# Down weights issued by GpSimd on a queue of its own in a two-layer hybrid trunk

### What is the reference?

```python
def hier_moe(hn, w_group, b_group, w_router, b_router, w_gate_e, w_up_e, w_down_e):
    ...
    out = jnp.zeros((n_tok, D), F32)
    for g in range(MOE_GROUPS):                 # 4 groups of 8 experts, D = 1024, d_ff = 256
        hid = (jax.nn.silu(jnp.einsum('nd,edf->nef', t, w_gate_e[g]))
               * jnp.einsum('nd,edf->nef', t, w_up_e[g]))
        hid = hid * combine[:, g, :, None].astype(hid.dtype)
        out = out + jnp.einsum('nef,efd->nd', hid, w_down_e[g]).astype(F32)
    return out.astype(hn.dtype).reshape(Bsz, S, D)
```

### What was edited?

The function `down` and its loop go from the program of SyncE to that of GpSimd, with the same waits. SyncE issues only gate and up rows in the expert stage. On GpSimd the three down parts ahead of the first pass come before the two reciprocal roots of the norm of the expert stage, all the others behind them. The load of the final gain moves ahead of the down loads of the last layer.

```diff
-            def experts(l, u, g, down_ahead=()):
+            def experts(l, u, g):
...
                         sp.dma_start(up_part[i][:, :, :], src).then_inc(up_part_in[i], 16)
-                    for i in range(2):
-                        if (b, i) not in down_ahead:
-                            down(l, u, g, b, i)
...
-                filled(sp, l, JOB[(("xpv", 3), 0)])
-                settle(sp)
-                drained(sp, l, JOB[(("cq", 1), 4)])
-                settle(sp)
-                down(l, before, 0, 0, 0)
-                down(l, before, 0, 0, 1)
-                down(l, before, 0, 1, 1)
-                experts(l, before, 0, down_ahead=[(0, 0), (0, 1), (1, 1)])
-                for i in range(1, PLAIN):
-                    experts(l, before + i, i, down_ahead=[(0, 0)] if i == 1 else [])
+                for i in range(PLAIN):
+                    experts(l, before + i, i)
...
+            def down(l, u, g, b, i):
+
+                if i == 0:
+                    pool.wait_ge(dn_s, u * NB + (b + 1))
+                else:
+                    pool.wait_ge(ds_s, u * (2 * NB) + (2 * b + 2))
+                settle(pool)
+                src = w_down[l, g, b * BE:(b + 1) * BE].rearrange("j (k p) n -> p k j n", p=P)
+                pool.dma_start(drows[2 * b + i][:, :, :], src[:, i]).then_inc(d_in_sem[2 * b + i], 16)
+
+            def downs(l, u, g, ahead=()):
+
+                for b in range(NB):
+                    for i in range(2):
+                        if (b, i) not in ahead:
+                            down(l, u, g, b, i)
...
+                filled(pool, l, JOB[(("xpv", 3), 0)])
+                settle(pool)
+                drained(pool, l, JOB[(("cq", 1), 4)])
+                settle(pool)
+                down(l, before, 0, 0, 0)
+                down(l, before, 0, 0, 1)
+                down(l, before, 0, 1, 1)
                 for t in range(TT):
                     power(l * NORMS + 4 + t, st_[:, 18 + t:19 + t])
-
-            pool.wait_ge(filled_s, (DEPTH - 1) * NJ + JOB[(("router", 1), 0)] + 1)
-            pool.dma_start(fgain, gain_final).then_inc(fin_in, 16)
+                if l == DEPTH - 1:
+                    filled(pool, l, JOB[(("router", 1), 0)])
+                    settle(pool)
+                    pool.dma_start(fgain, gain_final).then_inc(fin_in, 16)
+                downs(l, before, 0, ahead=[(0, 0), (0, 1), (1, 1)])
+                for i in range(1, PLAIN):
+                    downs(l, before + i, i, ahead=[(0, 0)] if i == 1 else [])
+                total = passes(pool, PO, l)
+                with pool.Fori(PLAIN, total) as i:
+                    downs(l, before + i, group_of(PO, i))
+
```

More of the change, by code:

```diff
@@ L511, in drain_inc @@
             ins.then_inc(drained_s[OWNER[job]], 1)
+        PO = mybir.EngineType.Pool
         PE, AC, VE, SP = (mybir.EngineType.PE, mybir.EngineType.Activation, mybir.EngineType.DVE, mybir.EngineType.SP)
@@ L597, in chunk @@
                     halves(rows(w[l], a, a + NCOL))
[L599 to L604, removed]
-                settle(sp)
-                src = w_down[l, g, b * BE:(b + 1) * BE].rearrange("j (k p) n -> p k j n", p=P)
-                sp.dma_start(drows[2 * b + i][:, :, :], src[:, i]).then_inc(d_in_sem[2 * b + i], 16)
-            def experts(l, u, g, down_ahead=()):
+            def experts(l, u, g):
                 for b in range(NB):
@@ L668, in power @@
                 nc.gpsimd.tensor_tensor(r, r, cst[:, C_MH:C_MH + r.shape[1]], ALU.pow).then_inc(rstd_rdy, 1)
+            def down(l, u, g, b, i):
[11 more added lines that the diff above has]
+                            down(l, u, g, b, i)
             pool.wait_ge(cst_in, 16)
             for l in range(DEPTH):
+                before = passes_before(pool, PO, l)
                 pool.wait_ge(prm_in, l * 16 + 16)
```

### Where does the old version spend its time?

One profiled execution on the slowest core, in us unless ns is written; L12 is line 12 of the kernel. 1 busy time (PEld: TensorE's weight loads), 2 busy tenths in 40 slices (PEclk: granted clock), 3 DMA queues, 4 the chain that ended last, 5 costly groups with the idle time before them and its releaser, 6 DMA issues.

```text
span 1571.3 us, 22447 instructions
## 1 busy us (share of the span) xinstructions
PE 1428.7 (91%) x9140; PEld 1044.5 (66%) x9140; DVE 734.7 (47%) x1550; ACT 356.9 (23%) x702; POOL 66.8 (4%) x64
## 2 busy tenths in 40 slices
PE   7999999999999987777699999999999999787684
PEld 5885667899998554334268856588999985444241
DVE  3473446666975341111135734575779743321122
ACT  2221546501111121001122224473011021110010
POOL 0000420000000000000000013200000000000000
PEclk9999999999999998889999999999999999998898
DMA  8443233336641679999963442232464417999996
GB/s 297 159 148 121 107 108 108 107 89 254 225 161 56 267 305 378 419 417 416 395 228 120 148 161 80 81 111 104 158 248 164 170 45 301 368 376 418 415 417 260
DMA packets 115703, 350.00 MB, mean 223 GB/s; under 512 B 11665, under 2 KB 13969, under 8 KB 99217
## 3 DMA queue, kind: packets, MB, share of 16 engines
q1 hardware_dynamic: 114912, 345.95, 57.6%
q0 software_dynamic: 688, 2.62, 0.4%
HBM read 347.50 MB, written 1.05 MB: 222 GB/s over the span
## 4 chain that ended last, share of the span: by engine, by line
PE 47%; issue 15%; DMA 7%; DVE 2%; ACT 0%; SPq 0%; DVEq 0%; POOL 0%; POOLq 0%
PE bank L797 10%; PE bank L748 10%; PE bank L767 9%; DMA ga<-in_w_down_e 6%; PE bank L800 5%; PE bank L1078 2%; PE bank L1107 2%; PE bank L724 2%; DMA wring<-in_w_up_e 1%; PE bank L1150 1%; PE bank L1003 1%; PE bank L914 1%; PE bank L1133 1%; PE bank L990 0%; PE bank L903 0%
## 5 line engine op out<-in xcount | busy, mean ns | idle before, releaser
L767 PE MATMUL bank<-hT,wring 128*128 128x256 f32 x1280 | 281.9, 380 | 0.0
L767 PEld LDWEIGHTS bank<-hT,wring 128*128 128x128 f32 x1280 | 241.3, 190 | 35.9 <-issue 3.3
L748 PE MATMUL bank<-wring,hT 128*128 128x512 f32 (+2 forms) x576 | 217.5, 534 | 0.0
L1107 PE MATMUL bank<-wring,big 128*32 128x256 f32 x2048 | 141.5, 438 | 58.8 <-DMA wring<-in_w_up_e 41.1
L748 PEld LDWEIGHTS bank<-wring,hT 128*128 128x128 f32 x576 | 104.5, 191 | 105.3 <-issue 103.3
L1107 PEld LDWEIGHTS bank<-wring,big 128*32 128x32 f32 x2048 | 71.4, 125 | 127.2 <-DMA wring<-in_w_up_e 45.0
L1946 DVE TENSOR_TENSOR h<-bank,h 128x512 f32<-128x512 f32 x64 | 44.2, 691 | 113.0 <-PE bank L1150 113.0
L1546 DVE SCALAR_TENSOR_TENSOR scr<-bank,prm,scr 128x255 f32<-128x255 f32 (+1 forms) x144 | 62.7, 477 | 58.3 <-ACT scr L1205 55.6
L1078 PE MATMUL bank<-big,xn 128*128 128x256 f32 x256 | 74.6, 454 | 14.8 <-DVE big L1864 14.8
L1939 DVE TENSOR_TENSOR big<-bank,big 128x256 f32<-128x256 f32 x16 | 6.8, 425 | 166.5 <-ACT big L1351 166.5
L1078 PEld LDWEIGHTS bank<-big,xn 128*128 128x128 f32 x256 | 67.3, 335 | 24.4 <-DVE big L1864 19.7
(11 more groups left out here) (299 smaller groups left out, 1951.7 us busy)
## 6 DMA issues: line engine op xcount, KB each, us to landing
wring<-in_w_in SPq DMA_DIRECT2D x68, 1024.0 KB, 7.0
wring<-in_w_gate_e SPq DMA_DIRECT2D x16, 4096.0 KB, 20.2
wring<-in_w_up_e SPq DMA_DIRECT2D x16, 4096.0 KB, 21.2
wring<-in_w_ssd_o SPq DMA_DIRECT2D x16, 1024.0 KB, 6.2
wring<-in_w_ckv SPq DMA_DIRECT2D x16, 1024.0 KB, 7.5
scr<-in_w_down_e SPq DMA_DIRECT2D x8, 2048.0 KB, 28.4
ga<-in_w_down_e SPq DMA_DIRECT2D x8, 2048.0 KB, 30.1
qq<-in_w_down_e SPq DMA_DIRECT2D x8, 2048.0 KB, 25.8
```

Of the source, the lines that this page charges most:

```text
L748: ins = nc.tensor.matmul(bank[bank_of(job)][:, 0:width], src[:, k, t * P:(t + 1) * P], wring[:, SLOT[c], k, 0:width], start=i == 0, stop=i ...
L767: ins = nc.tensor.matmul(bank[bank_of(job)][:, i * SEQ:(i + 1) * SEQ], wring[:, SLOT[c], k, m:m + P], src[:, k, :], start=n == 0, stop=n = ...
L1107: ins = nc.tensor.matmul(bank[b][j * S:(j + 1) * S, i * F:(i + 1) * F], xg[:, k, e:e + S], up_part[i][:, j, k * F:(k + 1) * F], start=k == ...
```

### How long did it take before?

| what | value |
|---|---|
| median of three runs | 1572.61 us (1572.56 to 1574.87) |
| the profiled execution: its own time | 1573.15 us |
| its span | 1571.3 us |
| TensorE busy | 1428.7 us (91%) |
| GpSimd busy | 66.8 us (4%) |
| moved by the queue of SyncE | 345.95 MB |
| moved by the queue of GpSimd | 2.62 MB |
| mean granted TensorE clock | 0.971 |
| expert stage of the first layer | about 522 to 784 us |
| expert stage of the second layer | about 1300 to 1565 us |

### What happened to the run time?

The edit cost 0.79% of the run time.

| | median | range | ratio to before (95% interval) |
|---|---|---|---|
| before | 1573.46 us | 1572.56 to 1574.87 | |
| after | 1585.88 us | 1584.90 to 1587.63 | 1.0079 (1.0062 to 1.0097) |

The account below looks back on a forecast made before the run. The prediction took the middle of an expert stage as DMA-bound and summed 7 - 9.2 - 1 to about 3 us slower per layer, 5 to 6 in all: 1578 us, range 1562 to 1590; chance of slower 0.52.

Parts of the forecast that it names:

- What bounds the stage: Middle of an expert stage: DMA engines full at 419 GB/s, and no new order of issue shortens a pass's 60 us.
- The tail, 9.2 us per layer: End of each layer: up rows land last, leaving 11.1 us behind the last byte in place of 1.92; 9.2 us lost.
- The gain, 7 us per layer: Start of the expert stage: earlier down parts fill idle DMA time at 565 to 569 and 600 to 624 us.
- the 1 us put down to fewer queued loads: When TensorE scatters and gathers, fewer loads are queued: perhaps 1 us more lost per layer.
- nothing was charged for GpSimd's queue: Down parts on GpSimd's queue: 2 MB may take some 20 us, buffers are free longer than that, so no cost.
- The strongest way to the other side: Queues share, down parts lag, up rows don't come last: 7 us per layer stay, about 1559 us; chance of faster 0.26.

### Why was the prediction right, and which term was too small?

The prediction was a sum for each layer: 7 us gained by filling idle DMA time, 9.2 us lost because the up weights would land last, about 1 us lost because fewer loads would be queued, and nothing for the move to GpSimd's queue. That adds up to 3.2 us per layer, 6.4 us in all; the prediction gave 5 to 6 us, and 1578 us. Measured were 12.4 us and 1585.88 us.

The main cause of the slowdown is the tail: in each layer the up weights now land last, which costs 19.7 us in the two layers together, and the idle DMA time that the change fills gives back only 7.3 us. The direction and the tail were forecast. That only 7.3 us come back and not 14 was not, and that is what the second queue does.

**What bounds the stage: held.** The bytes of the middle move at 417 GB/s after and 419 before. No order of issue raised that rate; only holes and the tail moved.

**The tail, 9.2 us per layer: held.** In each layer's last pass the down weights land ahead of the gate and up weights, so the up weights come last, and behind them stand the up products, the hidden tile and the down products. The traces of after have 11.65 and 11.89 us, in the two layers, between the first use of the up weights and the last scatter; before, 1.94 us stood behind the last down part. That is 9.7 and 9.95 us more. With one change to the kernel before, the down weights first in the last pass alone and all on SyncE's queue, the time rose by 17.5 us, 8.7 us per layer. With all on SyncE's queue and the down weights first in every pass but the last one, it fell to 5.7 us below the kernel before.

**The gain, 7 us per layer: held in one queue, halved in two.** The second half's down part of the first pass filled the hole at 565 to 569 us (8 GB/s before, 418 after), and later parts the one at 600 to 624 us (365 before, 415 after). With the early order and everything on SyncE's queue, the last load waited for came 7.2 and 7.5 us sooner in the two layers, counted from the first scatter. In the changed kernel it came only 3.7 and 3.6 us sooner. For the early order in one queue the prediction's terms make 3.2 us per layer; measured were 3.8 us in all (1577.38 us), 1.9 per layer. No run shows the 1 us put down to fewer queued loads; 9.2 less 7 alone would have been nearer.

**The step that missed: nothing was charged for GpSimd's queue.** The same early order cost 3.8 us on SyncE's queue and 12.4 us on GpSimd's: the queue of its own costs 8.6 us, 4.3 us per layer, more than two thirds of the net loss. In the traces 7.4 us of it are gain that is lost again (14.7 us of gain in one queue, 7.3 in two) and 1.1 us a longer tail. (The two were timed in different runs; the kernel before differed by 0.1 us between them.) The prediction looked at how long GpSimd's queue takes to land a transfer, and asked whether down weights might come too late. They came sooner than before: 17.6 to 27.4 us from their issue, by part, against 25.8 to 30.1. The cost falls on the others. While both queues have work they move equal numbers of packets, 384 and 382 at 587 to 598 us, and as the up weights' packets are about 8 KB and the down weights' about 4 KB, the up weights get two thirds of the engines (65.7%) and the down weights a third (35.7%), 418 GB/s together. So a down part not needed for another half pass takes bandwidth from up weights that TensorE waits for: in the first pass's second half it waited 10.92 us for them, against 6.29 us before and 6.27 us with the same early order in one queue. In the second pass the up weights were used 15.05 us after the gate weights, and 9.93 us after them in one queue. TensorE then frees the next buffers late, and a hole opens at 625 to 632 us (255 GB/s; 419 at 624 to 632 us with one queue) and another at 750 to 755 us (277 GB/s; 426 with one queue).

The Trainium skill, page "DMA: Bandwidth & Descriptors", section "Queues, rings and completion order", states that each DMA engine takes turns between the queue rows that have work, a packet at a time. The trace agrees, with its 384 and 382 packets, as the profile counts them, in the same 11 us. The same page's section "Issuing engines are not separate DMA queues" says that transfers started from different engines interleave on the same 16 DMA engines; the 101% that the two shares add up to agree with it.

**How strong sharing is without the early issue.** With GpSimd's queue kept and the down weights asked for only when the up weights of the same half were, the kernel took 1606.04 us, 32.5 us more than the kernel before, which asks for them under the same waits in one queue. The last load waited for came 13.8 us later in the two layers together, and the tail was there as well, 19.2 us. So the change is a costly queue (+32.5 us by itself) of which the earlier issue gives back 20 us, and the parts don't simply add: what early issue is worth depends on the queue.

**The strongest way to the other side** was that sharing would let the down weights lag, so that the up weights would not come last, and 1559 us would result. The sharing was real, but the down weights of the last pass, issued at 727.90 and 729.62 us, landed some 20 us later (19.4 and 22.5 us), ahead of the moment at which the up weights were even issued, 754.75 us. And with the down weights asked for late on GpSimd's queue, the last scatter still stood 11.4 us behind the first use of the up weights.

**What stays open.** That turns between the queues, and not something in GpSimd's way of writing descriptors, make the 8.6 us is read from the equal packet counts, the full sum of rates and the 15.05 against 9.93 us. It wasn't tried with a second queue of another engine, nor with GpSimd's queue and the late order in the last pass alone.

### What carries over to other kernels?

Where a stage is bound by DMA, order its loads by what stands behind each: the last to land should be the one with the least work left to do, and the order of the last pass may differ from that of the passes before it. A second queue is not only a way around a blocked issuer. It takes the order away from the first queue's transfers, so prefetches that can wait belong behind urgent loads in one queue. How the engines were split followed the packets here: equal numbers of them, so that the queue with packets of twice the size moved twice the bytes. Ask for prefetches as early as their buffer allows, up to the last pass: in one queue that was the fastest of the six kernels (1567.86 us).

### What did the runs show that was not expected?

The same transfers, asked for under the same waits, cost 32.5 us more in two queues than in one (1606.04 against 1573.55 us), although the engines stayed full while both queues had work (417 GB/s at 692 to 719 us). (The first gate weights of the first layer were asked for sooner, at 501.01 against 523.74 us, and used at 564.83 against 565.30 us.) Of the loss, 19.2 us are the tail, since the up weights came last here too. The rest is in the holes that follow, such as 316 GB/s at 603 to 626 us, where the order of arrival had kept TensorE from freeing its buffers in time.

TensorE's granted clock adds to each late load. In the first layer of the changed kernel 64 up products that began after waits of 6.4 to 11.4 us took 4.95 to 6.11 us, and 64 gate products after waits under 1 us took 3.66 us. In the kernel with late issue on GpSimd, up products ran from 597.31 us, behind a wait of 9.13 us; the granted clock was 0.50 at 598 to 600 us and 0.90 on average at 600 to 603 us. Of its two levels, 1.2 and 2.4 GHz, the lower one is thus in force for the first part of the up products that follow a late load.
